# Turning the hidden activations two units earlier, and freeing their accumulator from VectorE, in an expert feed-forward loop

### Which function is being tuned?

```python
def expert_choice_ffn(h, w_router, w1, w3, w2):
    ...
    g, idx = lax.top_k(aff.T, cap)
    xe = xt[idx]
    hid = jax.nn.silu(jnp.einsum('ecd,edf->ecf', xe, w1)) * jnp.einsum('ecd,edf->ecf', xe, w3)
    ye = jnp.einsum('ecf,efd->ecd', hid, w2) * g[..., None].astype(h.dtype)
    out = jnp.zeros_like(xt).at[idx.reshape(-1)].add(ye.reshape(-1, D))
    return out.reshape(B, S, D)
```

### Which lines change?

The transposes of `hid` move from four units after the end of their job to two. The slot search keeps its distance of two units behind the second turn and so moves from unit 22 to unit 20; the row turn stays at unit 38. The helper `after` moves the matching items of ScalarE and VectorE to earlier chunks. The accumulator is reported free by VectorE's multiplication itself instead of by TensorE at the turn, and VectorE drains before it reports `hid` ready.

```diff
-TURN_AT = [JOB_UNITS * (q + 1) + 4 for q in range(4)]
-SLOTS_AT, ROWS_AT = TURN_AT[1] + 2, TURN_AT[3] + 2
+TURN_AT = [JOB_UNITS * (q + 1) + 2 for q in range(4)]
+SLOTS_AT, ROWS_AT = TURN_AT[1] + 2, TURN_AT[3] + 4
...
                     rows_ = ROWS_OF[half]
                     pe.wait_ge(hid_ready, (l * PAIRS + e) * 4 + (q + 1))
-                    pe.sem_inc(mm_empty[job_turn(q) % 2], 1)
                     wait_t_empty(pe, l, turn, e)
...
                     dve.wait_ge(silu_out, (l * PAIRS + e) * 4 + (q + 1))
                     tt(hid[0:rows_, n * 512:(n + 1) * 512], mm[j % 2][0:rows_, 512:1024], tmp[n][0:rows_, 0:512],
-                       ALU.mult).then_inc(hid_ready, 1)
+                       ALU.mult).then_inc(mm_empty[j % 2], 1)
+                    dve.drain()
+                    dve.sem_inc(hid_ready, 1)
```

### What did one profiled run look like?

The page is one execution under the profiler, slowest core; times in us unless marked ns, Lnnn a source line. Parts: engine busy times, 40 slices in busy tenths (PEclk is TensorE's granted clock), DMA queues, the critical chain, the costliest instruction groups (busy, mean ns, idle before and its releaser), DMA issues.

```text
span 3254.6 us, 45414 instructions
## 1 busy us (share of the span) xinstructions
PE 2878.9 (88%) x16038; PEld 2238.1 (69%) x16038; DVE 2027.2 (62%) x3177; ACT 1638.3 (50%) x2378; POOL 223.3 (7%) x272
## 2 busy tenths in 40 slices
PE   6979988988978999999978799889799699999994
PEld 3758855877965776776646697569698477777773
DVE  3363245355357999999834523543743699999994
ACT  3152334234236777777533523332432477777773
POOL 0050012011000000000002300110200000000000
PEclk8999999999988999999989899999999799999996
DMA  7103200321426999999811031013113399999991
GB/s 276 57 29 111 83 28 27 111 86 53 162 75 246 342 336 333 335 336 340 294 68 59 27 132 62 1 52 135 38 40 123 114 349 332 339 339 333 337 347 47
DMA packets 280124, 564.22 MB, mean 173 GB/s; under 512 B 14040, under 2 KB 19872, under 8 KB 279328
## 3 DMA queue, kind: packets, MB, share of 16 engines
q1 hardware_dynamic: 273056, 543.33, 46.8%
q10 hardware_dynamic: 4448, 9.87, 0.8%
q0 software_dynamic: 2464, 8.91, 0.8%
HBM read 546.44 MB, written 15.63 MB: 173 GB/s over the span
## 4 chain that ended last, share of the span: by engine, by line
PE 66%; DVE 17%; issue 6%; ACT 6%; ACTq 2%; DVEq 1%; DMA 1%; POOL 0%; POOLq 0%; SPq 0%
PE mm L961 21%; PE mm L1455 18%; DVE w_lo L1982 7%; PE mm L974 5%; PE mm L1208 2%; PE mm L1002 2%; DVE x L1990 2%; ACTq L1920 2%; DVE scratch L1982 1%; PE oo L1230 1%; PE oo L932 1%; DVE scratch L2194 1%; PE tp L1217 1%; PE oo L1318 1%; ACT w_hi L1515 1%
## 5 line engine op out<-in xcount | busy, mean ns | idle before, releaser
L1982 DVE TENSOR_TENSOR w_lo<-ring,w_hi 128x1024 fp32r<-128x1024 f32 x768 | 912.2, 1219 | 66.5 <-ACT w_hi L1515 50.4
L1515 ACT ACTIVATE w_hi<-ring 128x1024 fp32r<-128x1024 f32 x768 | 803.4, 1059 | 275.8 <-PE mm L1455 253.7
L1982 DVE TENSOR_TENSOR ring_lo<-ring,dw_hi 128x512 fp32r<-128x512 f32 x200 | 135.8, 683 | 434.6 <-ACT dw_hi L1515 434.3
L1515 ACT ACTIVATE dw_hi<-ring 128x512 fp32r<-128x512 f32 x200 | 123.9, 624 | 474.2 <-PE mm L961 469.5
L961 PE MATMUL mm<-h_hi,ring_lo 128*128 128x320 f32 (+1 forms) x1344 | 317.5, 318 | 20.2 <-DVE ring_lo L1982 14.0
L961 PE MATMUL mm<-h_lo,dw_hi 128*128 128x320 f32 (+1 forms) x1344 | 310.2, 312 | 0.0
L961 PE MATMUL mm<-h_hi,dw_hi 128*128 128x320 f32 (+1 forms) x1344 | 309.5, 312 | 0.0
L961 PEld LDWEIGHTS mm<-h_hi,ring_lo 128*128 128x128 f32 (+1 forms) x1344 | 225.3, 190 | 51.6 <-issue 37.0
L961 PEld LDWEIGHTS mm<-h_lo,dw_hi 128*128 128x128 f32 (+1 forms) x1344 | 227.1, 189 | 1.2
L961 PEld LDWEIGHTS mm<-h_hi,dw_hi 128*128 128x128 f32 (+1 forms) x1344 | 226.2, 189 | 1.2
L1455 PE MATMUL mm<-w_lo,xa_hi 128*80 128x512 f32 x512 | 204.8, 400 | 15.5 <-DVE w_lo L1982 9.5
(11 more groups left out here) (280 smaller groups left out, 5377.5 us busy)
## 6 DMA issues: line engine op xcount, KB each, us to landing
ring<-in_w_ff SPq DMA_DIRECT2D x384, 1024.0 KB, 6.6
ring<-in_w_ada SPq DMA_DIRECT2D x48, 1024.0 KB, 7.3
ring<-in_w_gate SPq DMA_DIRECT2D x24, 1024.0 KB, 5.8
ring<-in_w_in SPq DMA_DIRECT2D x16, 1024.0 KB, 8.5
ring<-in_w_o SPq DMA_DIRECT2D x8, 1024.0 KB, 8.1
x_spill<-x SPq DMA_DIRECT2D x2, 2560.0 KB, 12.8
ring<-in_w_br_da SPq DMA_DIRECT2D x4, 1024.0 KB, 6.3
ring<-in_w_br_mla SPq DMA_DIRECT2D x4, 1024.0 KB, 6.3
```

The lines of the kernel that those rows point to most:

```text
L1515: return act.activation(out, in_, ACT.Copy, scale=scale)
L1982: return dve.tensor_tensor(out, in0, in1, op)
```

### How long did it take before?

| | |
|---|---|
| time, median of 3 runs | 3256.94 us (3256.39 to 3258.97) |
| the profiled execution | 3256.39 us, span 3254.6 us |
| TensorE (PE) busy | 2878.9 us, 88% |
| VectorE (DVE) busy | 2027.2 us, 62% |
| ScalarE (ACT) busy | 1638.3 us, 50% |
| chain that ended last | PE 66%, DVE 17%, issue 6%, ACT 6% |
| `ring<-in_w_ff` loads | 384 of 1024 KB, 6.6 us from issue to landing |

### What did the forecast say?

The prediction took TensorE as setting the pace; 0.65 + 0.6 + 0.4 - 0.25 = 1.4 us a pair over 16 pairs gave about 22 us, taken as 20, hence 3276 us, range 3259 to 3291.

### Faster or slower?

Slower: a run takes 1.1% more time than it did.

The changed kernel takes 3295.31 us (median; 3290.94 to 3296.38) against 3256.93 us, a ratio of 1.0114 with a 95% interval of 1.0097 to 1.0132. That is 38.4 us more, over 16 pairs 2.4 us each.

The account below looks back on a forecast made before the run.

Parts of the forecast that it names:

- AF0: First job's turn: about 0, as the second-oldest combine already waits for an update VectorE makes behind that product; drains included.
- AF1: Second job's turn: a 1.3 us TensorE stall, less 0.71 us the slot search had waited; net about +0.65 us.
- TensorE sets the pace: Expert stage: TensorE busy 74.1 of 76.8 us a turn of the pair loop, so TensorE time added is mostly lost.
- The earlier release of the accumulator buys nothing: Accumulator: job q+2, which needs it, starts four units after even the old release; no gain.
- BF0 and BF1: Last two jobs' turns: ahead of their products by about 0.6 and 0.4 us; 0.25 us ahead of the row turn goes.
- The strongest way to the other side: Stalls only replace idle time VectorE's backlog forces in AF1's stretch, both later waits vanish: about 3250 us; chance of faster 0.12.

### Why the time came out at 3295 us, and where the forecast of 3276 us missed

The main cause: two units after the end of a hidden job (AF0, AF1, BF0, BF1, the four of a pair) TensorE has caught up with ScalarE and VectorE. Between the end of the job and the turn (the transposes of `hid`) stand one rounding (1.06 us), one subtraction (1.2 us), the product itself (0.68 us) and 0.2 to 0.3 us until the turn starts, while two units of TensorE are only about 2.75 us. So TensorE stands still at the turn, for 1.11, 0.54 and 0.33 us in a pair, in a loop in which it has little idle time to absorb this. The move of the turns alone, with the old signalling, took 3288.9 us against 3256.2; putting them at three units, with everything else of the change kept, took 3261.7 us.

- **TensorE sets the pace, added TensorE idle time is lost.** Right. It was busy 74.1 of 76.8 us a pair before, and the turn of the loop grew to 79.1 us.
- **The earlier release of the accumulator buys nothing.** In agreement with the traces: the moved turns cost 2.0 us a pair without it and 2.4 with it and the drain. It was not tried without the drain.
- **AF1: a stall of 1.3 us, 0.7 us given back at the slot search, net 0.65 us a pair.** Right in size, with both terms a little small. With the AF0 and AF1 turns and the search moved alone and the old signalling, TensorE lost 1.4 us at the AF1 turn, from start to start, and got 1.0 us back at the search; the kernel took 9.5 us more, 0.6 us a pair. Behind the jobs AF0 and AF1 VectorE is behind with its list, because it also adds the sums of the pair before, and TensorE had to wait for it somewhere anyway. With the product made earlier the stall at the AF1 turn disappeared and came back as 1.30 us ahead of the slot search.
- **BF0 and BF1: 0.6 and 0.4 us, less 0.25 us given back at the row turn, so 0.75 us a pair.** This step failed in size. With only these two turns moved the kernel took 22.0 us more, 1.4 us a pair. The 0.25 us were not there to give back: they were idle time of the weight load ahead of the row turn, while the matmul stream itself went on, and the row turn's first matmul started 0.23 us after the matmul in front of it, before and after. The stalls were sized too small as well. The forecast let TensorE restart 0.1 us or less behind the product's end; in the run with only these turns moved it took 0.28 us. In that run the turns started 1.03 and 0.83 us after the matmul in front of them, where 0.23 us is normal, which is 0.80 and 0.60 us lost. And the first matmul behind a stalled turn starts 0.41 us after the turn, where it had been 0.35 us, which adds 0.1 us a pair.
- **AF0: about 0, the drains inside the figures.** Right for the move, wrong for the drain, which got no term of its own. It delays VectorE's next instruction by 0.3 us. At AF0 this lands on a list that TensorE waits for: the combine's wait grew from 0.39 to 0.74 us a pair. The slot search, too, costs 0.3 us more than with the turns moved alone: it starts 0.47 us after the matmul in front of it and takes 0.91 us, where that was 0.23 and 0.81 us. Against this the three stalled turns start about 0.1 us sooner each, as the report behind the drain reaches TensorE 0.18 us after the product's end and not 0.28 us. The three add up to about 0.35 us a pair, as do the traced turns of the loop, 79.0 to 79.2 us against 78.7 without the drain. By the times it is 5.7 us (+38.4 against +32.7 us), which alone would be weak evidence, as the intervals of the two ratios overlap.
- **The sum.** 1.4 us a pair was forecast and 2.4 measured: 0.6 (AF0 and AF1), 1.4 (BF0 and BF1) and 0.4 (drain). Read from start to start in the changed kernel's trace it is 0.7 (AF1, less what the search gives back), 0.8 (BF0), 0.5 (BF1), nothing at the row turn and 0.3 (the combine), 2.3 us. The direction and the main mechanism were right, the range was too low.
- **The strongest way to the other side, that the stalls only replace idle time that VectorE forces anyway.** True for 1.0 of the 1.4 us at AF1 and for nothing else. In BF0 and BF1 VectorE has no such backlog, and nothing comes back.

The parts do not add up for the signalling. Alone, with the turns left at four units, the drain and direct release cost 23 us; on top of the moved turns they cost 5.7 us. With the turns at four units they lengthen the wait ahead of the slot search from 0.71 to 1.00 us and the combine's from 0.39 to 0.73 us, 0.6 us a pair, and after the first of these TensorE's clock fell to half (granted 0.53) in some turns of the loop, which took 78.9 us instead of 77.3. With the turns at two units that wait is all but gone, and no such drop shows in the trace. The profiled execution, with five drops, took 3274.6 us, 18 us more than before, which these two costs explain: 16 times 0.6 us and five times 1.6 us are 18 us. The others took 3279 to 3280 us at a slightly lower mean clock (0.944 to 0.945 against 0.946). That would fit eight drops, an estimate; how many they had was not seen.

### What carries over to other kernels?

An item that TensorE does "later, beside its other work" needs at least the distance that the producers' lists need: add up what stands in front of the item on each engine between the end of the job and the item, and compare that with the units in between. One unit too few cost 33 us here, and one unit was enough to get it back. Size a stall by the distance between matmul starts, as the idle time shown leaves out the tail of the matmul in front of it (1.03 - 0.23 = 0.80 us lost where 0.64 us idle were shown). Count a wait as something to regain only if the matmul row shows it; idle time of the weight load alone is hidden behind matmuls that are still running. And a stall's length is not its price: ask who would have been waited for next if it weren't there.

### What did the runs show of the hardware?

- With a drain and a separate report behind the product, VectorE's next instruction started 0.89 to 0.92 us after the product's start; without them it was 0.60 us. TensorE, which waited for the product, started 0.18 us behind its end with them and 0.27 to 0.29 us without.
- TensorE's clock fell to the lower of its levels (granted 0.50 to 0.53) after a wait of only 1.00 us (1.30 us in the kernel with the earlier product), followed by the slot search, whose eight three-column matmuls take 0.9 us. Other turns of layer 0 in the same traces with nearly the same wait (0.97 to 0.99 us, 1.30 to 1.37 us) kept the full clock. In layer 0 it did not fall in any turn of the loop where this wait was 0.71 us, nor after a stall of 1.11 to 1.27 us that was followed by transposes and full matmuls. One drop is seven or eight matmuls at 0.43 us instead of 0.23 us, about 1.6 us. The Trainium skill, TensorE: Matmul & The Clock Gate, section "Wait — 56ns, not 53.3ns?", gives 0.427 and 0.216 us for 512 columns at the two levels; the trace agrees with the first and shows 0.23 us for the second, with a weight load before each matmul.
